# Head 0's input projection in twelve chunks multiplied inside the modulation loop, with an event order of its own for heads 0 and 1

## The chip, the cores and the metric

The kernel runs on the 8 cores of one Trainium2 chip. Every core holds all 768 tokens (256 context, 512 own sequence) of the input, computes 64 of the 512 output rows, and reads all weights itself; there is no communication between cores. The metric is the device time in microseconds of the slowest core.

## The reference, cut to what matters

One layer of a block with two kinds of heads. The layer's input is modulated by six vectors that come from a conditioning vector, projected by `w_in` to eight groups of 1024 columns (8 heads of 128 columns each), and the groups feed eight attention heads and eight gated recurrent heads:

```python
m = adaln(c, w_ada[l], b_ada[l])              # silu(c) @ w_ada + b, six vectors of 2048
sh1, sc1, gt1, sh2, sc2, gt2 = ...
qd, kd, vd, qh, zf, zb, ih, gh = split_projection(modulate(h, sh1, sc1) @ w_in[l])
qd = apply_axial_rope(qd, rope); kd = apply_axial_rope(kd, rope)
o_da = da_output(diff_attend(qd, keys, vals, lam), ...)       # softmax attention, 8 heads
logf_f, k_f = hgrn_gates(zf, lbf)                             # gates of the recurrence,
logf_b, k_b = hgrn_gates(zb, lbb)                             # forward and backward
o_f, _ = hgrn2_chunk_scan(qh, k_f, logf_f, ih, s_fc)
h_new = finish_layer(h, concatenate([o_da, o_hg]), ..., w_out, ln1, w_ff1, w_ff2, ln2)
```

All is float32. The kernel multiplies a float32 matrix as a high and a low part (three products, high x high, high x low, low x high).

## The kernel before, in words

The kernel is written out by hand: each engine has its own program, and semaphores order them. Every weight arrives as a chunk of 128 x 1024 float32 (0.5 MB), is split by ScalarE into its high part (`split_hi`, L1141) and by VectorE into its low part (`split_lo`, L1479), and stands then in one of four ring slots `w2_0` to `w2_3` until TensorE has multiplied it (semaphore `chunk_used`). Chunks land in two buffers `raw0` and `raw1`; the load of chunk n + 2 is issued by SyncE (SP queue) when `split_lo(n)` is done. Each queue does its work strictly in the order of the program.

**The modulation loop.** The first two of the six modulation vectors must be there before anything can be projected. 32 transfers of 1 MB (`wada_early`) land in four buffers `adar0` to `adar3`, and each is split in two halves: 64 halves, n = 0 to 63. Each half goes through the same ring of four slots: ScalarE L1170 (high), VectorE L1561 (low), TensorE L916 (four products; `ada0_done`). Eight halves make a group; behind a group come a row copy on ScalarE (L1164) and a small columns product on TensorE (`columns`, L794, at the fourth half of the next group). Behind every second group VectorE makes modulations of four input tiles (`modulations`, L1548 to L1552, at half slot 4 of 16), GpSimd applies them to four tiles of x (L727), ScalarE and VectorE split each (`x_hi` L1155 at slots 6, 8, 10, 12; `x_lo` L1556 one slot later, semaphore `x_ready`). The x tiles come by the ScalarE queue, four buffers.

**Where head 0 stood in it.** The projections per head are three stripes (ZF 512 tokens wide, ZB and K 768 wide; two chunks each, a chunk is 8 of the 16 input tiles, `project`, L825) and the own products (q, q of the recurrence and output gate of the 64 own tokens, `project_own`, L845). Head 0's own weights came in eight narrower chunks of six blocks (`wsmall`, 128 x 768). Two of them were split behind half 31 and two behind half 47, and multiplied ahead of the next group. The other four and the six stripe chunks were multiplied behind the loop (`FIRST`, L59), where six chunks were loaded into freed buffers of the loop (`IN_PLACE`).

**The heads.** From head 0's last chunks on, TensorE multiplies stripe after stripe, with the next head's own chunks between them (`_order`, L73). Work of a head that isn't projection hangs on twelve events e = 0 to 11, two per stripe chunk: `slot(h, e)` on ScalarE (L1291) and VectorE (L1753), `post(h, e)` on TensorE. They do clamp, gates, a running sum and decay for both directions (L1641, L1663, L1694), the rotation of K (`rope_k`), scores, softmax and the mixing of the head before. `own_copy` and `own_take` on ScalarE and `turn_own` on TensorE bring the own products out of a PSUM bank that the next head's own chunks wait for (`qb_free`). Two accumulators `acc` take turns; their release is `main_free0/1`.

**Late sums.** The other four modulation vectors come from 128 transfers of 0.5 MB (`wada_late`), each one multiply-and-sum on VectorE (`ada_sum`, L1809; SP issues the transfer after next once a sum is done). They are hung on events and own chunks: 6 in head 0, 11 in head 1, 15 in each of heads 2 to 6, and more later.

Of the kernel before, what the change touches and what calls it, by code (L numbers as in the profile page):

```python
# [46 lines left out]
SMALL = KT // 2  # L47
SW = 3 * P
SMALL_CHUNK = 2 * SW
# [15 lines left out]
BIG_CHUNKS = HEADS * BIG  # L65
# [7 lines left out]
def _order():  # L73

    order = []
    for h in range(HEADS):
        after = AFTER_FIRST if h == 0 else AFTER
        stripes = [("stripe", c) for c in range(BIG)]
        for kind, c in FIRST + stripes[4:] if h == 0 else LAST if h == HEADS - 1 else stripes:
            order.append((kind, h, c))  # L80
            if kind == "stripe" and h + 1 < HEADS:
                order += [("own", h + 1, i) for i in range(OWN_CHUNKS) if after[i] == c]
    return order
# [6 lines left out]
BETWEEN = (0, 2, 2, 3)  # L90
STARTED = sum(BETWEEN)

EARLY = sum(BETWEEN[:3]) + RAW_A
IN_PLACE = len(FIRST) - EARLY
# [22 lines left out]
ADA_FIRST = (6, 7, 7, 8, 10, 11)  # L117
ADA_HEAD = (0, 1, 2, 3, 4, 5, 6, 7, 8, 10, 11)
ADA_OWN = (2, 3, 4, 5)
# [3 lines left out]

def ada_turns(h, e):

    return (ADA_FIRST if h == 0 else ADA_LAST if h == HEADS - 1 else ADA_HEAD).count(e)


def ada_own(h, i):

    return int(h > 1 and i in ADA_OWN)


assert sum(ada_turns(h, e) for h in range(HEADS) for e in range(EVENTS)) + sum(ada_own(h, i) for h in range(HEADS) for i in range(OWN_CHUNKS)) + sum(ADA_STEPS.values()) == ADA_TURNS
# [84 lines left out]
def build(nc, xc, xown, small, const, masks, wada_early, wada_late, wsmall, wown, wstream, out):  # L219
# [52 lines left out]
    mkf = nc.alloc_sbuf_tensor_at("mkf", [P, LEVELS + 1, OWN], f32, offset=chain_place)  # L272
# [26 lines left out]
    kf, ee = lf, g1  # L299

# [164 lines left out]
    def ring_at(n):  # L465

        return n + 2 * GROUP * sum(n >= sum(BETWEEN[:g]) for g in range(4))

    def ada_ring_at(n):

        return n + sum(BETWEEN[:n // (2 * GROUP)])

    RING_ORDER = {ada_ring_at(n): ("ada", n) for n in range(HALVES)}
    RING_ORDER.update({ring_at(n): ("chunk", n) for n in range(STARTED + RING_A)})
# [26 lines left out]
    def splits(n):  # L501

        if n < V0:
            return range(STARTED if n == STARTED else min(n + RING_A - 1, V0), min(n + RING_A, V0))
# [9 lines left out]
    def source(n):  # L514

        if n < A_CHUNKS:
            kind, h, c = ORDER[n]
            if kind == "own":
                return wsmall[c] if h == 0 else wown[OWN_CHUNKS * (h - 1) + c]
            return wstream[BIG * h + c]  # L520
        return wstream[BIG_CHUNKS + n - A_CHUNKS]
# [3 lines left out]
    small_numbers = {small_chunk(0, i) for i in range(SMALL)}  # L525

    def slots_of(h, c):

        if h == 0 and c < 4:
            return (6, 7) if c == 3 else ()  # L530
        at = LAST.index(("stripe", c)) if h == HEADS - 1 else c
        return (2 * at, 2 * at + 1)

    def width(n):
        return SMALL_CHUNK if n in small_numbers else CW

    def stripe_done(h, k):

        return big_chunk(h, 2 * k + 1) + 1

    def small_done(h):
        return small_chunk(h, (SMALL if h == 0 else OWN_CHUNKS) - 1) + 1

    def bank_of(h, k):

        s = STRIPES * h + (LAST_ORDER.index(k) if h == HEADS - 1 else k)
        return acc[s % 2], main_free[s % 2], s // 2 + 1
# [48 lines left out]
    with nc.Block() as block:  # L596

        @block.sync
        def _(sp):
# [8 lines left out]
            def load(n):  # L608
                buf, loaded, _ = raw_of(n)
                sp.dma_start(buf[:, 0:width(n)], source(n)).then_inc(loaded, 16)  # L610

            for n in range(RAW_A):
                load(n)
            for t in range(4, ADA_EARLY):
                if t in (20, 28):

                    for n in range(sum(BETWEEN[:t // GROUP]), sum(BETWEEN[:t // GROUP]) + RAW_A):
                        sp.wait_ge(S["lo_ready"], n - RAW_A + 1)
                        load(n)

# [9 lines left out]

            sp.wait_ge(S["x_ready"], KT)
            sp.dma_start(cs[:, :, :], const[:, C_COS:C_MASK].rearrange("p (a n) -> p a n", a=2)).then_inc(S["table_loaded"], 16)
            sp.dma_start(before[:, :], const[:, C_MASK:C_PAIR]).then_inc(S["table_loaded"], 16)
            sp.dma_start(mkf[:, :, :], masks).then_inc(S["mask_loaded"], 16)
# [17 lines left out]
            for n in range(STARTED, A_CHUNKS):  # L652
                for m in splits(n):
                    if EARLY + IN_PLACE + RAW_A <= m + RAW_A < A_CHUNKS:
                        sp.wait_ge(S["lo_ready"], m + 1)
                        load(m + RAW_A)
                kind, h, c = ORDER[n]
                if kind == "own":
                    if ada_own(h, c):
                        ada_next()  # L660
                    continue
                for e in slots_of(h, c):
                    for _ in range(ada_turns(h, e)):
                        ada_next()

# [101 lines left out]
        def _(pe):  # L767
# [45 lines left out]
            def project(h, c, half):  # L813
# [3 lines left out]
                if half == 0:  # L817
                    chunk_ready(n)
                    if j == 0 and turn > 1:

                        pe.wait_ge(free, turn - 1)
                for kk in range(4 * half, 4 * half + 4):
# [9 lines left out]

# [1352 lines left out]
```

## Time and profile before

| what | us |
|---|---|
| median of 2 timed runs (lowest, highest) | 1269.04 (1262.87, 1275.2) |
| the profiled execution's own time | 1262.7 |
| its span, slowest core (core 6) | 1260.8 |
| spans of the eight cores | 1252.9 to 1260.8 |
| mean granted TensorE clock of the cores | 0.943 to 0.948 |
| TensorE matmul busy | 1109.7 (88%) |
| VectorE busy | 989.1 (78%) |
| ScalarE busy | 685.6 (54%) |
| bytes moved | 328.34 MB, mean 260 GB/s |

The busy shares are means over stages with different limits: the modulation loop (to about 140 us), the heads' projections (to about 600 us), the values and the output projection, and the two feed-forward products, which take the second half. All rows below are of core 6; times are from the start of its span. A matmul's mean duration overlaps the next one's, so a group of products is read by its start and its length as a whole.

### The profile page before, as it was taken

Reading aid. Unit: us, or ns where it says so; the run is one execution under the profiler, and the core shown is the slowest. Engines: PE = TensorE matmul, PEld = TensorE weight load, DVE = VectorE, ACT = ScalarE, POOL = GpSimd, SP = SyncE. Lnnn points to the kernel's source line nnn. Section 1 sums busy time; section 2 is a strip of 40 time slices with the busy share of each in tenths; the row PEclk is TensorE's granted clock in tenths of the full one; section 3 lists DMA queues with packets and bytes.
Section 4 is the critical chain, followed back from the end, with each engine's and each line's share of the span. In section 5 each row is a group of like instructions: output and inputs, shape, how many; then the busy total and the mean of one; then the engine's idle time right before and its main releaser. Section 6 shows DMA issues by size and latency. Waiting matters only on the chain.

```text
span 1260.8 us, 15289 instructions; the slowest of 8 cores (1252.9 to 1260.8 us)
## 1 busy us (share of the span) xinstructions
PE 1109.7 (88%) x5424; PEld 850.7 (67%) x5424; DVE 989.1 (78%) x1343; ACT 685.6 (54%) x905; POOL 65.8 (5%) x66
## 2 busy tenths in 40 slices
PE   4777998999999999996999999987789898978785
PEld 1222586888898888885888888855566566655564
DVE  4788657787878878886568766388899999998777
ACT  3776544344353534341466553355677878776664
POOL 0323300000000000000004000000000000010000
PEclk9888899999999999998999999988889998988878
DMA  8999765878887787765334477899999999999992
GB/s 274 321 329 342 234 194 166 260 240 254 247 270 231 250 250 246 249 224 166 118 107 136 135 254 263 276 299 332 326 334 338 328 329 342 331 328 336 335 330 98
DMA packets 87196, 328.34 MB, mean 260 GB/s; under 512 B 9936, under 2 KB 10576, under 8 KB 83024
## 3 DMA queue, kind: packets, MB, share of 16 engines
q1 hardware_dynamic: 84528, 320.53, 77.8%
q10 hardware_dynamic: 2592, 6.82, 1.6%
q8 instruction: 45, 0.74, 0.2%
q14 instruction: 31, 0.25, 0.1%
HBM read 326.78 MB, written 0.52 MB: 260 GB/s over the span
## 4 chain that ended last, share of the span: by engine, by line
DVE 33%; PE 26%; DMA 23%; issue 8%; ACT 5%; DVEq 3%; POOL 1%; ACTq 0%; SPq 0%; POOLq 0%
DVE w L1479 19%; PE sc L969 10%; DMA adab<-wada_late 7%; PE acc L825 5%; DMA rawb<-wstream 5%; DVE adab L1809 4%; DMA raw<-wstream 4%; ACT w L1141 3%; DMA xst<-xc 3%; DMA raw<-wown 3%; PE acc L1030 3%; PE acc L987 2%; DMA raw_ybuf<-wstream 2%; PE tb L810 1%; DVE g L1663 1%
## 5 line engine op out<-in xcount | busy, mean ns | idle before, releaser
L825 PE MATMUL acc<-x,w 128*128 128x512 f32 (+1 forms) x1920 | 372.2, 352 | 2.4 <-DVE w L1479 2.4
L825 PEld LDWEIGHTS acc<-x,w 128*128 128x128 f32 x1920 | 310.1, 190 | 49.9 <-issue 2.7
L1479 DVE TENSOR_TENSOR w<-rawb,w 128x1024 fp32r<-128x1024 f32 x215 | 255.9, 1244 | 26.7 <-ACT w L1141 25.7
L1141 ACT ACTIVATE w<-raw 128x1024 fp32r<-128x1024 f32 (+1 forms) x140 | 146.1, 1048 | 165.8 <-DMA raw<-wstream 100.1
L1141 ACT ACTIVATE w<-rawb 128x1024 fp32r<-128x1024 f32 x215 | 215.5, 1049 | 34.2 <-DMA rawb<-wstream 19.3
L1479 DVE TENSOR_TENSOR w<-raw,w 128x1024 fp32r<-128x1024 f32 (+1 forms) x140 | 168.6, 1214 | 76.9 <-ACT w L1141 76.5
L1809 DVE CUSTOM_DVE_ANT_0 adab<-adab,silrow 128x1024 f32<-128x1024 f32 x128 | 155.8, 1219 | 28.7 <-DMA adab<-wada_late 28.5
L1030 PE MATMUL acc<-w,fhl 128*128 128x512 f32 x508 | 143.5, 428 | 28.3 <-DVE w L1479 26.4
L1096 PE MATMUL sc<-w,uhl 128*128 128x512 f32 x512 | 146.9, 435 | 14.8 <-DVE w L1479 5.9
L1030 PEld LDWEIGHTS acc<-w,fhl 128*128 128x128 f32 x508 | 96.8, 202 | 66.8 <-ACT w L1141 32.3
L1096 PEld LDWEIGHTS sc<-w,uhl 128*128 128x128 f32 x512 | 101.6, 210 | 59.7 <-issue 21.9
L916 PE MATMUL sc<-w,silc 128*4 128x512 f32 x256 | 81.0, 456 | 44.9 <-DVE w L1561 41.8
L1561 DVE TENSOR_TENSOR w<-adar,w 128x1024 fp32r<-128x1024 f32 x64 | 78.3, 1247 | 27.8 <-ACT w L1170 27.5
L916 PEld LDWEIGHTS sc<-w,silc 128*4 128x4 f32 x256 | 20.8, 92 | 100.8 <-issue 64.7
L1170 ACT ACTIVATE w<-adar 128x1024 fp32r<-128x1024 f32 x64 | 64.9, 1050 | 40.3 <-DMA adar<-wada_early 29.5
L845 PE MATMUL qb<-w,x 128*128 128x384 f32 (+1 forms) x312 | 54.5, 317 | 5.7 <-ACT qc L1234 5.7
L845 PEld LDWEIGHTS qb<-w,x 128*128 128x128 f32 x312 | 49.1, 189 | 9.8 <-issue 8.0
L1276 ACT ACTIVATE xs<-tb 64x256 fp32r<-64x256 f32 (+3 forms) x74 | 34.3, 464 | 39.1 <-PE tb L810 38.6
L969 PE MATMUL sc<-dah,xs 128*128 128x512 f32 x192 | 50.3, 398 | 0.0
L969 PE MATMUL sc<-hgh,xs 128*128 128x512 f32 x192 | 46.6, 391 | 0.0
L1356 ACT ACTIVATE w<-sc 128x512 fp32r<-128x512 f32 x32 | 19.1, 597 | 44.6 <-PE sc L969 44.6
L1750 DVE TENSOR_TENSOR w<-sc,w 128x512 fp32r<-128x512 f32 x32 | 22.1, 690 | 23.7 <-ACT w L1356 23.6
(267 smaller groups left out, 1206.8 us busy)
## 6 DMA issues: line engine op xcount, KB each, us to landing
rawb<-wstream SPq DMA_DIRECT2D x222, 512.0 KB, 18.5
adab<-wada_late SPq DMA_DIRECT2D x128, 512.0 KB, 4.6
raw<-wstream SPq DMA_DIRECT2D x95, 512.0 KB, 5.2
adar<-wada_early SPq DMA_DIRECT2D x32, 1024.0 KB, 9.8
raw<-wown SPq DMA_DIRECT2D x41, 512.0 KB, 5.4
raw_ybuf<-wstream SPq DMA_DIRECT2D x16, 512.0 KB, 18.8
raw_mix<-wstream SPq DMA_DIRECT2D x14, 512.0 KB, 18.9
xst<-xc ACTq DMA_DIRECT2D x16, 384.0 KB, 9.5
```

The costliest lines, as they stand in the source:

```text
L825: ins = pe.matmul(bank[:, lo:hi], w2[slot_of(n)][:, w, kk * P:(kk + 1) * P], token_tiles(CK * j + kk, x)[:, lo // P:hi // P, :, :], start= ...
L845: ins = pe.matmul(qb[:, P * (b0 - 3 * t):P * (b1 - 3 * t)], x2[:, t, A0 // P, 1:3, :], w2[slot_of(n)][:, w, P * (b0 - first):P * (b1 - fir ...
L916: ins = pe.matmul(sc[0:4, g % 2 * 512:(g % 2 + 1) * 512], silc4[:, 2 * j + kk, :], w2[ada_ring_at(n) % RING_A][:, w, kk * 512:(kk + 1) * 512],
L969: ins = pe.matmul(bank, slab(i, t, x), maps[a][:, t, :], start=p == 0 and t == 0, stop=p == 2 and t == NT_TILES - 1)
L1030: ins = pe.matmul(acc_all[:, col:col + 512], act, w2[slot_of(n)][:, w, b * 512:(b + 1) * 512], start=first and w == 0, stop=last and w == ...
L1096: ins = pe.matmul(sc[:, 0:512], uhl[:, 2 * i + kk, :, :], w2[slot_of(n)][:, w, kk * 512:(kk + 1) * 512], start=i == 0 and kk == 0 and w == ...
L1141: act.activation(whi(slot)[:, 0:width(n)], buf[:, 0:width(n)], ACT.Copy).then_inc(S["hi_ready"], 1)
L1170: act.activation(whi(ada_ring_at(n) % RING_A), adar[t % 4][:, 2 * half:2 * half + 2, :].rearrange("p k n -> p (k n)"), ACT.Copy).then_inc( ...
L1276: ins = act.activation(unit_place(n, v, t0, t1, into), unit_source(at, t0, t1, rows), ACT.Copy)
L1479: tt(wlo(slot)[:, 0:w], raw_of(n)[0][:, 0:w], w2[slot].bitcast(f32)[:, 0, 0:w], ALU.subtract).then_inc(S["lo_ready"], 1)
L1561: tt(wlo(ada_ring_at(n) % RING_A), adar[t % 4][:, 2 * half:2 * half + 2, :].rearrange("p k n -> p (k n)"), w2[ada_ring_at(n) % RING_A].bit ...
L1809: dve.tensor_tensor_reduce(adab[b][:, :], adab[b][:, :], silrow[:, b * 1024:(b + 1) * 1024], 1.0, 0.0, ALU.mult, ALU.add, madd[:, t:t + 1] ...
```

## The change

Head 0's weights are laid out anew, as twelve full chunks of eight blocks. For each group of four input tiles there is one chunk with the ZF and ZB blocks of four tiles, and two chunks with the own blocks (three each) and the K block of two tiles. Chunk m is split behind half `AFTER_HALF[m]` and multiplied (`project_first`) behind that half's product: chunks 0 to 6 behind halves 27, 31, 35, 43, 47, 51 and 59, chunks 7 to 11 behind the last half. K's results stand in accumulator columns of their own. Their loads go between the `wada_early` transfers: chunks 0 and 1 ahead of transfers 12 and 14, chunks 2 to 7 ahead of 18, 20, 22, 26, 28 and 30; four instead of six go into freed loop buffers. The masks are loaded first of all instead of behind the loop.

Heads 0 and 1 get an order of their own (`SECOND`, `TRANSITION`): behind chunk 11 come head 1's first stripe chunk, three of its own chunks, its second, three own chunks, its third and fourth, four own chunks of head 2, its fifth, two own chunks of head 2, its sixth. Head 0's events 7 to 11 and head 1's 0 to 11 hang on these. Head 0's K is rotated in `rope_first`, ahead of `split_lo(14)`. The late sums of head 0 and some of head 1's (6 and 11 before; now 5 in head 1 alone, `ADA_SECOND`) go to the own chunks of heads 2 to 7, which have one each instead of four per head.

```diff
-AFTER_FIRST = (1, 1, 3, 3, 4, 4)
-FIRST = [("own", 0), ("own", 1), ("own", 2), ("own", 3), ("stripe", 0), ("stripe", 2)]
-FIRST += [("own", 4), ("own", 5), ("own", 6), ("own", 7), ("stripe", 1), ("stripe", 3)]
+GROUPS = 4
+FIRST = 3 * GROUPS
+AFTER_HALF = (27, 31, 35, 43, 47, 51, 59, 63, 63, 63, 63, 63)
+SECOND = [("stripe", 0)] + [("own", i) for i in range(3)] + [("stripe", 1)] + [("own", i) for i in range(3, 6)]
+SECOND += [("stripe", 2), ("stripe", 3), ("next", 0), ("next", 1), ("next", 2), ("next", 3), ("stripe", 4), ("next", 4), ("next", 5), ("stripe", 5)]
...
+AHEAD = RING_A - 1
+STARTED = FIRST + RING_A
+LOOP_FROM = STARTED - AHEAD
+EARLY = 8
+IN_PLACE = FIRST - EARLY
+FIRST_LOADS = {12: 0, 14: 1}
+FIRST_LOADS.update({(AFTER_HALF[n] + 3) // 2 + 3: n + RAW_A for n in range(EARLY - RAW_A)})
+TRANSITION = {("stripe", 1, 0): (), ("own", 1, 1): ((0, 7),), ("own", 1, 2): ((0, 8),), ("stripe", 1, 1): ((0, 9),),
+              ("own", 1, 5): ((0, 10),), ("stripe", 1, 2): ((0, 11), (1, 0)), ("stripe", 1, 3): ((1, 2), (1, 3), (1, 4)),
+              ("own", 2, 0): ((1, 5),), ("own", 2, 2): ((1, 6),), ("stripe", 1, 4): ((1, 7), (1, 8), (1, 9)),
+              ("stripe", 1, 5): ((1, 10), (1, 11))}
...
-ADA_FIRST = (6, 7, 7, 8, 10, 11)
-ADA_OWN = (2, 3, 4, 5)
+ADA_SECOND = {("own", 1, 0), ("own", 1, 3), ("own", 1, 4), ("stripe", 1, 3), ("stripe", 1, 4)}
...
+            def project_first(n):
+                g, part = divmod(n, 3)
+                slot = slot_of(n)
+                chunk_ready(n)
+                if n == 0:
+                    pe.wait_ge(S["silrow_ready"], 1)
+                if part == 0:
+                    for kk in range(4):
+                        k = 4 * g + kk
+                        pe.wait_ge(S["x_ready"], k + 1)
+                        for i, (w, x) in enumerate(PASSES):
+                            first, last = k == 0 and i == 0, k == KT - 1 and i == 2
+                            tiles = token_tiles(k, x)
+                            zf, zb = (w2[slot][:, w, P * b:P * (b + 1)] for b in (kk, 4 + kk))
+                            pe.matmul(acc_all[:, 0:BANK], zf, tiles[:, 0:4, :, :], start=first, stop=last, skip_group_check=True)
+                            pe.matmul(acc_all[:, 1024:1024 + BANK], zb, tiles[:, 0:4, :, :], start=first, stop=last, skip_group_check=True)
+                            ins = pe.matmul(acc_all[:, 1024 + BANK:1024 + NT], zb, tiles[:, 4:6, :, :], start=first, stop=last, skip_group_check=True)
+                else:
+                    for b in range(2):
+                        k = 4 * g + 2 * (part - 1) + b
+                        for w in range(2):
+                            pe.matmul(qb[:, 0:SW], x2[:, k, A0 // P, 1:3, :], w2[slot][:, w, SW * b:SW * (b + 1)],
+                                      start=k == 0 and w == 0, stop=k == KT - 1 and w == 1, skip_group_check=True)
+                        for i, (w, x) in enumerate(PASSES):
+                            tiles, key = token_tiles(k, x), w2[slot][:, w, 2 * SW + P * b:2 * SW + P * (b + 1)]
+                            pe.matmul(K0_X, key, tiles[:, 2:6, :, :], start=k == 0 and i == 0, stop=k == KT - 1 and i == 2, skip_group_check=True)
+                            ins = pe.matmul(K0_CONTEXT, key, tiles[:, 0:2, :, :], start=False, stop=k == KT - 1 and i == 2, skip_group_check=True)
+                ins.then_inc(S["chunk_used"], 1)
...
+                    for m in range(FIRST):
+                        if AFTER_HALF[m] == n < HALVES - 1:
+                            project_first(m)
...
+            for i in range(3):
+                split_hi(late + i)
+                x_hi(KT - 4 + i)
+            x_hi(KT - 1)
+            for m in range(late + 3, FIRST + 1):
+                split_hi(m)
+            gate_chain(0, 0)
+            own_copy(0)
+            split_hi(FIRST + 1)
+            own_take(0)
+            for m in range(FIRST + 2, STARTED):
+                split_hi(m)
...
+            clamp(0, 0)
+            split_lo(FIRST + 1)
+            rope_first()
+            split_lo(FIRST + 2)
+            dve.wait_ge(S["mask_loaded"], 16)
+            dve.tensor_copy(mk[:, :, :], mkf[:, :, :])
+            dve.wait_ge(S["zero_ready"], 2)
+            take_own(0)
+            split_lo(FIRST + 3)
```

## Rows read from the trace of the kernel before

**Rows 1.** The page, busy tenths in 40 equal slices of the span
```profile
PE   4777998999999999996999999987789898978785
DMA  8999765878887787765334477899999999999992
```

**Rows 2.** Windows: us, busy us of each engine (instructions), clock, DMA share, GB/s
```profile
66.00:136.00 70.00, 52.15 (x200) 18.67 (x200) 57.49 (x61) 49.35 (x56) 18.90 (x16) 0.88 1.00 333
140.45:262.29 121.84, 115.34 (x632) 100.18 (x631) 83.40 (x139) 52.41 (x76) 9.41 (x12) 0.97 0.65 205
262.29:320.16 57.87, 56.46 (x325) 49.36 (x324) 48.55 (x85) 24.12 (x36) 0.00 (x0) 1.00 0.80 246
```

**Rows 3.** Timeline of PE in the loop: start us, length us, line, operation, count, idle before
```profile
69.20 1.05 PE L794 MATMUL tb<-pairs,arow 4*128 4x2 f32 x8
...
77.84 4.49 PE L916 MATMUL sc<-w,silc 128*4 128x512 f32 x16 [0.24 <-DVE w L1561]
82.26 1.05 PE L794 MATMUL tb<-pairs,arow 4*128 4x2 f32 x8
...
91.11 6.74 PE L916 MATMUL sc<-w,silc 128*4 128x512 f32 x16 [3.64 <-DVE w L1561]
...
99.44 1.05 PE L794 MATMUL tb<-pairs,arow 4*128 4x2 f32 x8
...
114.05 1.05 PE L794 MATMUL tb<-pairs,arow 4*128 4x2 f32 x8
...
131.31 1.05 PE L794 MATMUL tb<-pairs,arow 4*128 4x2 f32 x8
...
136.57 2.22 PE L916 MATMUL sc<-w,silc 128*4 128x512 f32 x8 [0.92 <-DVE w L1561]
```

**Rows 4.** Timeline of PE behind the loop, heads 0 and 1
```profile
156.10 3.15 PE L845 MATMUL qb<-w,x 128*128 128x384 f32 x16
...
161.17 5.73 PE L825 MATMUL acc<-x,w 128*128 128x512 f32 x24
...
179.19 8.49 PE L825 MATMUL acc<-x,w 128*128 128x512 f32 x48
...
192.14 10.07 PE L825 MATMUL acc<-x,w 128*128 128x512 f32 x48 [2.38 <-DVE w L1479]
203.67 0.88 PE L854 MATMUL qb<-stack,qs 128*128 128x64 f32 x6 [1.47 <-ACT qs L1226]
204.36 5.74 PE L825 MATMUL acc<-x,w 128*128 128x512 f32 x24
211.43 1.19 PE L845 MATMUL qb<-w,x 128*128 128x384 f32 x6 [1.33 <-ACT qc L1234]
...
262.29 5.73 PE L825 MATMUL acc<-x,w 128*128 128x512 f32 x24
```

**Rows 5.** Timeline of DVE: last modulations, last x tile
```profile
141.01 0.15 DVE L1552 COPY sm<-modc 128x1 f32<-128x1 f32 x1
...
152.28 0.96 DVE L1556 TENSOR_TENSOR x<-xst,x 128x768 fp32r<-128x768 f32 x1 [2.10 <-ACT x L1155]
```

**Rows 6.** Load to landing (issues: median us last; chain: start, us); splits (count, busy, mean)
```profile
raw<-wstream SPq DMA_DIRECT2D x95, 512.0 KB, 5.2
...
169.34 3.38 DMA raw<-wstream
...
L1479 DVE TENSOR_TENSOR w<-raw,w 128x1024 fp32r<-128x1024 f32 x24 | 29.1, 1221 | 20.0 <-ACT w L1141 19.8
L1141 ACT ACTIVATE w<-raw 128x1024 fp32r<-128x1024 f32 x23 | 23.9, 1052 | 34.8 <-DMA raw<-wstream 23.8 <-DMA raw<-wown 7.5 <-PE acc L825 3.5
```

**Rows 7.** Windows of PE alone: us, busy us (instructions), granted clock, DMA share, GB/s
```profile
90.00:92.00 2.00, 0.89 (x3) 0.50 1.01 334
96.00:98.00 2.00, 1.71 (x6) 0.89 1.00 347
...
192.00:194.00 2.00, 1.86 (x6) 0.50 0.46 152
```

More of the change, by code:

```diff
@@ L73, in _order @@
 def _order():
[L75 to L79, printed above, removed]
+    order = [("first", 0, i) for i in range(FIRST)]
+    order += [("own", 2, c) if kind == "next" else (kind, 1, c) for kind, c in SECOND]
+    for h in range(2, HEADS):
+        for kind, c in LAST if h == HEADS - 1 else [("stripe", c) for c in range(BIG)]:
             order.append((kind, h, c))
-            if kind == "stripe" and h + 1 < HEADS:
-                order += [("own", h + 1, i) for i in range(OWN_CHUNKS) if after[i] == c]
+            if h + 1 < HEADS:
+                order += [("own", h + 1, i) for i in range(OWN_CHUNKS) if AFTER[i] == c]
     return order
@@ L114, with events_of, late_sums @@
 ADA_TURNS = 128
-ADA_FIRST = (6, 7, 7, 8, 10, 11)
 ADA_HEAD = (0, 1, 2, 3, 4, 5, 6, 7, 8, 10, 11)
-ADA_OWN = (2, 3, 4, 5)
+ADA_SECOND = {("own", 1, 0), ("own", 1, 3), ("own", 1, 4), ("stripe", 1, 3), ("stripe", 1, 4)}
 ADA_LAST = tuple(e for e in (0, 1, 2, 3, 4, 5, 7, 8) for _ in range(2))
 ADA_STEPS = {m: 2 if m > 12 else 1 for m in range(3, KT)}
+def events_of(n):
+    kind, h, c = ORDER[n]
+    if ORDER[n] in TRANSITION:
+        return TRANSITION[ORDER[n]]
+    if kind == "own":
+        return ()
+    at = LAST.index(("stripe", c)) if h == HEADS - 1 else c
+    return ((h, 2 * at), (h, 2 * at + 1))
+def late_sums(n):
+    kind, h, c = ORDER[n]
+    if kind == "own" and h > 1:
+        return 1
+    return int(ORDER[n] in ADA_SECOND)
 def ada_turns(h, e):
[L126 to L134, printed above, removed]
+    return 0 if h < 2 else (ADA_LAST if h == HEADS - 1 else ADA_HEAD).count(e)
+assert sum(late_sums(n) + sum(ada_turns(h, e) for h, e in events_of(n)) for n in range(LOOP_FROM, A_CHUNKS)) + sum(ADA_STEPS.values()) == ADA_TURNS
 X_MOD, X_HI, X_LO = 4, (6, 8, 10, 12), (7, 9, 11, 13)
@@ L299, in build @@
     kf, ee = lf, g1
+    mkf = nc.alloc_sbuf_tensor_at("mkf", [P, LEVELS + 1, OWN], f32, offset=da_place + 5 * HO * 4)
+    kf0 = daf[:, 0:3, HO // 2:HO]
+    rope0 = [hgf[:, 2 * i:2 * i + 2, HO // 2:HO] for i in range(2)]
     cur[0] = start_place
@@ L465, in ring_at @@
     def ring_at(n):
-        return n + 2 * GROUP * sum(n >= sum(BETWEEN[:g]) for g in range(4))
+        return n + (AFTER_HALF[n] + 1 if n < FIRST else HALVES)
     def ada_ring_at(n):
-        return n + sum(BETWEEN[:n // (2 * GROUP)])
+        return n + sum(a < n for a in AFTER_HALF)
     RING_ORDER = {ada_ring_at(n): ("ada", n) for n in range(HALVES)}
-    RING_ORDER.update({ring_at(n): ("chunk", n) for n in range(STARTED + RING_A)})
+    RING_ORDER.update({ring_at(n): ("chunk", n) for n in range(STARTED)})
     def wait_ring(eng, at):
@@ L922, in _ @@
                         columns(g - 1)
+                    for m in range(FIRST):
+                        if AFTER_HALF[m] == n < HALVES - 1:
+                            project_first(m)
             columns(HALVES // GROUP - 1)
-            pe.wait_ge(S["silrow_ready"], 1)
-            for kind, h, c in ORDER[sum(BETWEEN[:3]):]:
+            for kind, h, c in ORDER[AFTER_HALF.index(HALVES - 1):]:
+                if kind == "first":
+                    project_first(c)
+                    continue
                 if kind == "own":
                     project_own(h, c)
-                    if h == 0 and c == SMALL - 1:
-                        turn_own(0)
+                    if (h, c) == (2, 1):
+                        mixed_maps(0)
                     continue
@@ L1765, in slot @@
                 if h < HEADS - 1:
-                    if e == 6:
+                    if e == 6 and h > 0:
                         clamp(h, 0)
@@ L1829, in _ @@
                         ada_sum()
+                for _ in range(late_sums(n)):
+                    ada_sum()
             last = HEADS - 1
```

214 lines of the change are left out of this document (108 added, 106 removed).

## The prediction

> **What bounds the kernel now.** I read the page's slices first: TensorE fills only part of the first four slices, which lie under the modulation loop, while the DMA engines are nearly full there; from the fifth slice to the middle of the span TensorE is the full one [rows 1]. The windows sharpen this: in 70 us inside the loop TensorE works 52.2 us, VectorE 57.5 us and ScalarE 49.4 us; in a plain head of the projection stage it works 56.5 of 57.9 us while VectorE has 48.6 us of work; between the loop and head 2 it works 115.3 of 121.8 us [rows 2]. So TensorE work taken out of the projection stage is worth its whole length, if it can be put where TensorE idles. The PE timeline of the loop tells where that is: the large gap (3.6 us ahead of 91.11) stands behind the columns product at 82.26, where VectorE, GpSimd and ScalarE make the first x tile of a group of four; elsewhere the gaps are about half a microsecond per half [rows 3]. The timeline behind the loop gives the price of each product and the marks that I count from: last half done at 138.8 (136.57 + 2.22), head 2 begins at 262.29 [rows 3, 4].
>
> **Moved: head 0's products.** A ZF chunk (8 input tiles) costs 5.73, a ZB or K chunk 8.49, sixteen own products of 384 columns 3.15 [rows 4]. The new ZF+ZB chunk holds four tiles of each: (5.73 + 8.49) / 2 = 7.1. The new own+K chunk holds two tiles: 8.49 / 4 + 4 x 3.15 / 16 = 2.9. Four and eight of them: 51.6 us. Chunks 0 to 6 go into the loop (3 x 7.1 + 4 x 2.9 = 32.9 us), where two pairs of own chunks (8 products each) go out; 7 to 11 stay behind it: 7.1 + 4 x 2.9 = 18.7.
>
> **What the loop gets longer by.** The ring has four slots. Behind a ZF+ZB chunk only three halves can be prepared; the fourth waits until TensorE has finished it. Three halves last 1.1 us each on TensorE (16 products 4.49 [rows 3]), so TensorE runs without a gap, but the loop moves at its pace, not at VectorE's. From half 27's columns product on (ends 70.25) it must do 7.1 + 4.49 + 2.9 + 4.49 + 1.05 = 20.0 until the next columns product ends; before, that was 83.31 - 70.25 = 13.1: +7.0. Then comes the chain columns, modulations, GpSimd, x tiles, whose 17 us (83.31 to 100.49) do not change: chunk 2 (2.9) lies in the 3.6 us gap, hidden; uncovered it would cost 2.9. Chunk 3 opens the same stretch again: 20.0 against 115.10 - 100.49 = 14.6: +5.4. Chunk 5 is hidden like chunk 2. Chunk 6 and the last four halves: 7.1 + 4.49 = 11.6 against 138.79 - 132.36 = 6.4: +5.2. Sum 17.6 us. The DMA engines get 8 loads of 0.524 MB and the masks (0.23 MB) ahead of the last half, instead of four of 0.393 and two of 0.524: +1.8 MB, 5.4 us at the 333 GB/s of [rows 2]; they lie inside the 17.6, apart from what comes before half 28 (0.5 MB, up to 1.5 us; I take 0.5, a third, since four buffers of 1 MB stand between loads and splits). The SP queue is not held up: each new load waits for a chunk split several halves earlier.
>
> **Behind the loop.** I call M the end of modulations(3), 141.2 before [rows 5]. Before, M to head 2 is 121.1 us. After, TensorE starts chunk 7 one split later (1.2), has 18.7 for chunks 7 to 11, then head 1. A head's period is 57.9, with one wait of 1.3 in head 1; the six own chunks of head 2 that are still inside it are part of the period, the six of head 1 come on top (6 x 1.1: 1.19 less the overlap with the next product [rows 4]), and head 0's turn_own 0.9 too: 57.9 - 1.3 + 6.6 + 0.9 = 64.1. Sum without waits: 84.0. Now the waits. split_hi(8) is queued on ScalarE behind x_hi(12), which waits for GpSimd: chunk 8 is late by 1.4. The last x tile is ready 12.0 behind M (153.2 - 141.2 [rows 5]); chunk 9 needs it at M + 13.7 (1.2 + 2.9 + 1.4 + 2.9 + three tiles of 1.8), so nothing. own_copy(0) on ScalarE waits for chunk 11 (M + 21.3), and split_hi(13) is behind it; then rope_first and take_own(0) stand ahead of the splits 14 and 15 on VectorE, some 3.3 and 1.8 us: chunk 15 is late by 1.4. From there it is the two raw buffers: the load of n + 2 waits for split_lo(n), so two chunks take one landing, one split on ScalarE and one on VectorE, 4.2 + 1.05 + 1.22 = 6.5 us [rows 6]. I take 4.2 between 3.4 (a load alone) and 5.2 (the median). The order is stripe, own x 3, stripe, own x 3: an own chunk feeds TensorE for only 1.1 us, so chunks 16, 19 and 20 are late by 2.4, 1.5 and 2.5. Then two wide chunks (17 us) let the ring fill. Waits together 9.2, and the stretch is 93.2: 27.9 shorter. With landings of 3.4 it is 2.4 less, of 5.2 about 3 more.
>
> The clock: a gap of 2.4 us before (ahead of 192.14) was followed by a granted clock of 0.50 and a wide chunk of 10.07 instead of 8.49 [rows 4, 7]. I take the same for chunk 20: 1.6. The Trainium skill ("TensorE: Matmul & The Clock Gate", "The HAM clock gate") has it that idleness puts the array at half rate and sustained work gives the full rate back. By that rule chunk 16 loses its first part too, some 1.7 more; the chain of loads behind it hides this, so the sum stays.
>
> **Late sums.** Head 0's and head 1's turns go to the own chunks of heads 2 to 7: two more per head in heads 2 to 6, 2 x 1.3 us on VectorE, which goes from 48.6 to 51.2 of 57.9 us [rows 2]. TensorE's work covers them: 0. If the cover were gone, 2.6 x 5 = 13 us. In the shortened stretch VectorE has 26 splits (31.7), 11 sums (14.3), x tiles (4.4) and two heads' other work (2 x 14.7, from 48.6 less 27 x 1.25): 80 of 93 us, so it just fits. The stages behind the heads are not touched; their loads start with their products and shift along.
>
> **Sum.** 27.9 - 17.6 - 0.5 - 1.6 = 8.2 us. The profiled execution took 1262.7 us (span 1260.8), the lower of the two timed runs 1262.9, their median 1269.0; I reckon against 1262.7: 1254.5, say 1255.
>
> **Rivals.**
> - The loop hides the products (chance 0.2): its end moves only with the 1.8 MB, 5.4 us. For it: the DMA engines are full throughout. Against: only three halves run ahead of a 7.1 us product. 27.9 - 5.4 - 1.6 = 20.9: 1242.
> - Half clock in the products (0.17), the slower side. In the loop the granted clock falls to 0.5 after each x gap and is 0.5 at 90 to 92 us [rows 7]. If chunks 0, 3 and 6 start in such a stretch and do half their work there, each costs 3.6 more: 1255 + 10.7 = 1266; all of it, 1276. It decides from 8.2 / 3 = 2.7 us per product. Against: before, the clock is back from 96 to 98 us on, some 3 us ahead of where chunk 3 begins. The Trainium skill ("TensorE: Matmul & The Clock Gate", "HAM oscillation — how this bites in real kernels") says that short bursts between waits run at half rate each time; by that rule the 2.9 us chunks inside the x gaps would rather keep the clock up, and bursts of own chunks behind the loop lose it.
> - VectorE or the loads bind head 1 (0.15): pairs of chunks take 7.5 to 8 us, the events press together, and 8 us more are lost: 1263.
> - The added sums show in heads 2 to 6 (0.05): up to 13 us, 1268.
> - The forecast as above: 0.43; its own range 1249 to 1260.
>
> **Numbers.** 2% is about what a measurement of this kernel can tell from no change. Faster than 1237.5 needs the first rival with short landings besides: 0.08. Over 1288 needs two of the slower ones at full price: 0.04. The rest, 0.88, is within 2%. The range 1240 to 1271 takes in the first rival and the slower ones at their stated prices, but not the clock at full price or a loop without any stall.
>
> **What would show it.** The last half's product should end near 157 (138.8 + 18.1), with TensorE gapless from each ZF+ZB chunk to the next columns product; near 145 speaks for the first rival. The chunks 0, 3 and 6 at 7.1 us each, or 10 and more at half clock. Head 2's first stripe near 254. Gaps of 1 to 2.5 us ahead of chunks 15, 16, 19 and 20, ended by ScalarE behind a raw load. Periods of 57.9 us from head 2 on. I am wrong if the loop ends elsewhere by over 5 us, or if heads 2 to 6 lengthen.

## The result and the profile after

The change makes the kernel slower: a median of 1290.1 us over 11 runs (1285.7 to 1297.0) against 1266.5 us over 10 runs of the kernel before, a ratio of 1.019 (95% interval 1.016 to 1.023). The forecast was 1255 in a range of 1240 to 1271. In some executions the cores of one die show a lower granted clock and take longer; the ratios and marks below leave such cores out. The profiled execution took 1291.0 us, the span of its slowest core, core 5, is 1289.1. The rows of after below are of that core.

The page first. TensorE's tenths in the first slices are up (4, 7, 8, 9 where [rows 1] have 4, 7, 7, 7). Slices 5 to 8, behind the loop, are at 8 and 7, with a granted clock of 0.8 in three of them (the middle line), and slices 13 to 19, in the heads, have 8s and a 7 where [rows 1] have only 9s:

```profile
PE   4789887899998989897999999989688888978875
...
PEclk9899888998999999999999999989699989999888
DMA  8999734577787877776424459889999999999992
```

The windows of after: 70 us in the loop, from the last columns product to head 2, and head 2 (columns as in [rows 2]):

```profile
66.00:136.00 70.00, 61.93 (x287) 35.58 (x287) 51.06 (x55) 42.35 (x48) 17.72 (x16) 0.95 0.99 327
...
152.70:264.04 111.34, 94.11 (x474) 81.56 (x475) 70.69 (x115) 49.64 (x72) 10.91 (x12) 0.88 0.50 165
264.04:326.53 62.49, 59.62 (x324) 52.24 (x324) 50.10 (x87) 24.34 (x37) 0.00 (x0) 0.95 0.74 236
```

Against [rows 2] the loop does more (61.9 busy instead of 52.2), the stretch behind it is shorter by 10 us though it holds 21 us less TensorE work, and a plain head is longer by 4.6 us.

To see where the time goes, the same marks were read in the PE timelines of all eight cores and averaged (us):

| | before | after | difference |
|---|---|---|---|
| last columns product starts | 140.8 | 152.7 | +11.9 |
| from there to head 2 (its own products are turned) | 121.1 | 113.1 | -8.0 |
| five periods, heads 2 to 6 | 5 x 57.1 | 5 x 61.6 | +22.1 |
| from head 7 to the values' first product | 68.4 | 67.4 | -1.0 |
| values' first product | 616.0 | 641.1 | +25.1 |

The forecast had +18.1 for the first line, -26.3 for the second and 0 for the third. The sums hung on heads 2 to 6 cost 22 us (the experiments below show that it is the sums), and what the change does up to head 2 costs 4 us more where it was to bring 8.

**The loop.** Timeline of PE in after:

```profile
65.37 1.05 PE L811 MATMUL tb<-pairs,arow 4*128 4x2 f32 x8
...
73.48 3.87 PE L970 MATMUL sc<-w,silc 128*4 128x512 f32 x16
77.33 0.59 PE L876 MATMUL qb<-w,x 128*128 128x384 f32 x2
...
80.19 3.86 PE L970 MATMUL sc<-w,silc 128*4 128x512 f32 x16
83.97 1.05 PE L811 MATMUL tb<-pairs,arow 4*128 4x2 f32 x8
...
93.19 1.09 PE L970 MATMUL sc<-w,silc 128*4 128x512 f32 x4 [2.40 <-DVE w L1624]
95.19 3.23 PE L970 MATMUL sc<-w,silc 128*4 128x512 f32 x8 [0.92 <-DVE w L1624]
...
101.51 1.05 PE L811 MATMUL tb<-pairs,arow 4*128 4x2 f32 x8
...
146.50 3.87 PE L970 MATMUL sc<-w,silc 128*4 128x512 f32 x16
151.04 1.05 PE L811 MATMUL tb<-pairs,arow 4*128 4x2 f32 x8 [0.68 <-ACT arow L1224]
```

The ZF+ZB chunk runs from 66.42 to 73.48 (7.1 us), the own+K chunk from 77.33 to 80.19 (2.9), with no gap up to the columns product at 83.97; both prices and the missing gap are the forecast's. The step from the end of one columns product to the end of the next takes 85.02 - 66.42 = 18.6 us, not 20.0: four halves take 3.87 where [rows 3] had 4.49. The next stretch, from 83.97 to 101.51, is 17.5 (17.2 in [rows 3]), with chunk 2 inside; what is left of the x gap is 2.4 us.

**Behind it.** Timeline of PE, the idle time before each in brackets:

```profile
154.01 0.98 PE L876 MATMUL qb<-w,x 128*128 128x384 f32 x2 [1.93 <-DVE w L1542]
...
185.57 1.18 PE L894 MATMUL qb<-w,x 128*128 128x256 f32 x6 [2.01 <-DVE w L1542]
188.20 8.16 PE L846 MATMUL acc<-x,w 128*128 128x512 f32 x24 [1.45 <-issue]
...
200.14 1.94 PE L894 MATMUL qb<-w,x 128*128 128x256 f32 x6 [1.74 <-DVE w L1542]
203.01 6.28 PE L846 MATMUL acc<-x,w 128*128 128x512 f32 x24 [0.94 <-DVE w L1542]
213.51 1.20 PE L903 MATMUL qb<-stack,qs 128*128 128x64 f32 x6 [4.22 <-ACT qs L1285]
214.47 9.88 PE L846 MATMUL acc<-x,w 128*128 128x512 f32 x48
...
241.75 10.01 PE L846 MATMUL acc<-x,w 128*128 128x512 f32 x48 [3.20 <-DVE g L1720]
```

The gaps ahead of chunks 15, 16, 19 and 20 are there (2.0, 1.5, 1.7, 0.9; forecast 1.4, 2.4, 1.5, 2.5). Two larger ones weren't foreseen: 4.2 us ahead of head 1's `turn_own`, 3.2 ahead of a stripe that waits for `clamp`. And chunk 16 takes 8.16 us, where the same 24 products took 5.73 before [rows 4]. The 24 products of 6.28 are the first half of chunk 20, 12 of 512 and 12 of 256 columns: half of a stripe chunk that takes 8.49 [rows 4], so 4.25 at the full clock.

**Head 2 and on.** The rows of DVE and of PE at one place of head 2:

```profile
284.86 1.23 DVE L1888 CUSTOM_DVE_ANT_0 adab<-adab,silrow 128x1024 f32<-128x1024 f32 x1 [1.32 <-DMA adab<-wada_late]
...
290.69 1.22 DVE L1888 CUSTOM_DVE_ANT_0 adab<-adab,silrow 128x1024 f32<-128x1024 f32 x1 [0.92 <-DMA adab<-wada_late]
...
292.08 0.31 DVE L1708 TENSOR_SCALAR dmat<-stack,sm,coef 128x64 f32<-128x64 f32 x1
294.07 1.23 DVE L1888 CUSTOM_DVE_ANT_0 adab<-adab,silrow 128x1024 f32<-128x1024 f32 x1 [1.69 <-DMA adab<-wada_late]
```

```profile
292.44 2.83 PE L921 MATMUL tb<-dmat,g 128*128 128x64 f32 x12 [2.49 <-DVE dmat L1708]
295.03 2.05 PE L894 MATMUL qb<-w,x 128*128 128x256 f32 x6
```

VectorE's sums wait for their transfers, the mixing matrix `dmat` queued behind them is late, TensorE waits 2.5 us for it, and its next products take nearly twice the time they took before (1.55 and 1.19 for the same two groups). The waits of core 5 over heads 2 to 6 say how often:

```profile
DVE adab L1888 <- DMA adab<-wada_late: 29.8, 25, 2.9
...
PE tb L921 <- DVE dmat L1708: 15.4, 5, 3.8
```

In the same five heads of before, on the same core, the sums waited 10.3 us in all, at most 1.2 at once, and TensorE never for `dmat`:

```profile
DVE adab L1809 <- DMA adab<-wada_late: 10.3, 17, 1.2
```

From issue to landing the late weights and the own chunks take 4.8 us (median) in after:

```profile
adab<-wada_late SPq DMA_DIRECT2D x128, 512.0 KB, 4.8
...
raw<-wown SPq DMA_DIRECT2D x42, 512.0 KB, 4.8
```

The windows of these five heads on core 5, before and after, show both parts of the loss. TensorE's products are the same (a few records are missing) and take 13.7 us more at a granted clock of 0.95 instead of 1.00, and its idle time grows by 12.7 us:

```profile
263.16:549.14 285.98, 282.11 (x1613) 246.72 (x1612) 239.05 (x417) 120.29 (x180) 0.00 (x0) 1.00 0.76 250
263.35:575.74 312.39, 295.80 (x1610) 259.42 (x1611) 249.70 (x435) 120.73 (x180) 0.00 (x0) 0.95 0.77 243
```

### The profile page after: what moved, and what is told of

It reads as the page before. It is cut to its first block, busy times and chain, and to the rows that moved or that the text cites. A ratio compares the mean times of both kernels' runs of the same rounds, so it can differ in the third digit from the quotient of the medians.

```text
span 1289.1 us, 15279 instructions; the slowest of 8 cores (1274.8 to 1289.1 us)
## 1 busy us (share of the span) xinstructions
PE 1126.7 (87%) x5424; PEld 870.8 (68%) x5424; DVE 988.6 (77%) x1341; ACT 683.7 (53%) x903; POOL 67.4 (5%) x66
## 4 chain that ended last, share of the span: by engine, by line
PE 39%; DVE 30%; DMA 18%; ACT 7%; DVEq 3%; issue 2%; ACTq 0%; SPq 0%
DVE w L1542 18%; PE acc L846 10%; PE sc L1028 9%; DMA adab<-wada_late 6%; ACT w L1201 4%; DVE adab L1888 4%; PE acc L1090 3%; DMA adar<-wada_early 3%; DMA rawb<-wstream 3%; PE sc L970 2%; PE acc L1047 2%; DMA raw<-wstream 2%; DMA raw_xo<-wstream 1%; DMA raw_mix<-wstream 1%; DVE w L1624 1%
## 5 line engine op out<-in xcount | busy, mean ns | idle before, releaser
L846 PE MATMUL acc<-x,w 128*128 128x512 f32 (+1 forms) x1680 | 335.8, 359 | 5.6 <-DVE g L1720 3.2
L846 PEld LDWEIGHTS acc<-x,w 128*128 128x128 f32 x1680 | 279.4, 196 | 49.7 <-issue 6.5
L1201 ACT ACTIVATE w<-raw 128x1024 fp32r<-128x1024 f32 x140 | 146.4, 1053 | 185.2 <-DMA raw<-wstream 79.8
L1542 DVE TENSOR_TENSOR w<-raw,w 128x1024 fp32r<-128x1024 f32 x140 | 170.6, 1221 | 80.6 <-ACT w L1201 80.4
L970 PE MATMUL sc<-w,silc 128*4 128x512 f32 x256 | 72.2, 424 | 33.6 <-DVE w L1624 32.9
L970 PEld LDWEIGHTS sc<-w,silc 128*4 128x4 f32 x256 | 20.8, 88 | 80.6 <-issue 44.4
L1028 PEld LDWEIGHTS sc<-hgh,xs 128*128 128x128 f32 x192 | 36.1, 194 | 7.0
```

Of the source, the lines that this page charges most:

```text
L846: ins = pe.matmul(bank[:, lo:hi], w2[slot_of(n)][:, w, kk * P:(kk + 1) * P], token_tiles(CK * j + kk, x)[:, lo // P:hi // P, :, :], start= ...
L970: ins = pe.matmul(sc[0:4, g % 2 * 512:(g % 2 + 1) * 512], silc4[:, 2 * j + kk, :], w2[ada_ring_at(n) % RING_A][:, w, kk * 512:(kk + 1) * 512],
L1028: ins = pe.matmul(bank, slab(i, t, x), maps[a][:, t, :], start=p == 0 and t == 0, stop=p == 2 and t == NT_TILES - 1)
L1201: act.activation(whi(slot), buf[:, :], ACT.Copy).then_inc(S["hi_ready"], 1)
L1542: tt(wlo(slot), raw_of(n)[0][:, :], w2[slot].bitcast(f32)[:, 0, :], ALU.subtract).then_inc(S["lo_ready"], 1)
```

## The experiments

Theory: most of the loss is the two added sums per head, by VectorE's waits for landings in two buffers. Rivals: the shifted order of the heads' events, VectorE's work itself, or transfers that the sums slow. For the stretch behind the loop: loads that land late, or the program order of the engines. Periods and stretches are means over the eight cores. The runs were made on several chips, and ratios compare kernels on one chip. The marks have an offset between chips: on the chip of the first four experiments the last columns product of a kernel with the loop of before came at 143.4 and 144.9 us instead of 140.8 to 141.6, and from the values' first product to the end it took, with the same sums in the values stage, 645 to 646 us instead of 640 to 642. So marks are compared on one chip where two such runs exist.

**The sums, from both sides.** In the first run the kernel after gives the sums on its own chunks 0 and 1 back: 12 of them run in the values stage. In the second the kernel before gets only the change's distribution of sums.

```diff
 # in the kernel after
-ADA_STEPS = {m: 2 if m > 12 else 1 for m in range(3, KT)}
+ADA_STEPS = {m: 2 for m in range(3, KT + 1)}
...
-        return 1
+        return int(c > 1)
 # in the kernel before
-ADA_OWN = (2, 3, 4, 5)
+ADA_OWN = (0, 1, 2, 3, 4, 5)
+ADA_SECOND = (1, 3, 5, 7, 10)
...
```

> The changed kernel, but the twelve late sums that it gave to the first two own chunks of heads 2 to 7 stand in the values stage instead (two per step). Seen so far: heads 2 to 6 last 62.5 us each in the changed kernel and 57.7 before, five times 4.8. Theory S (the added sums lengthen the heads): the periods of heads 2 to 6 fall back to 57 to 58.5 us and the start of the values stage comes 22 to 28 us earlier; the values stage may give back up to 12 x 1.3 = 16 us, so the whole is 1262 to 1280. Theory T (the new order of heads 0 and 1, or the loop, is what costs): the periods stay near 62 and the whole near 1290.

> The kernel before with only the distribution of the late sums taken from the change: none in head 0, five in head 1, six instead of four on the own chunks of each of heads 2 to 7. Theory S: heads 2 to 6 last 62 us each, less up to 5 us that heads 0 and 1 gain: 1280 to 1290. Theory T: the time of before, 1258 to 1266.

Measured: without the added sums the period falls from 61.6 to 56.8 us and the ratio from 1.019 to 1.002 (0.998 to 1.006). It isn't lower because the values stage, which has 12 sums more, takes about 5 us longer (650.6 against 645.0 to 646.0 in the other three runs on this chip, from its first product to the end), and the stages up to head 2 are still those of the change. Its values begin 20.8 us earlier than those of after, a little less than the 22 to 28 expected. Only the sums added to the kernel before: periods of 60.7 instead of 57.1 (62 was expected), ratio 1.009 (1.004 to 1.015). Heads 0 and 1 have 12 sums less, and the stretch from the last columns product to head 2 is 115.6 us instead of 121.1. So neither the moved products nor the event order is needed for the loss in the heads: it comes and goes with the sums.

**A third buffer for the late weights**, in the kernel after and in the kernel before. It lies in memory that is free until the values stage; SP issues each load one sum earlier.

```diff
+THREE = 111
+LATE_BUF = [t % 3 if t < THREE else (t - THREE) % 2 for t in range(ADA_TURNS)]
+LATE_NEXT = {max(s for s in range(t) if LATE_BUF[s] == LATE_BUF[t]): t for t in range(3, ADA_TURNS)}
...
+    adab.append(nc.alloc_sbuf_tensor_at("adab2", [P, D // 2], f32, offset=spare_place))
```

> The changed kernel with a third buffer for the late weights (in space that is idle until the last head), so that a transfer has two sums' time to land instead of one; work and bytes unchanged. Theory S1 (VectorE waits in its queue for landings: 29.8 us in heads 2 to 6 against 10.3 before): these waits fall below 5 us, periods fall to 57.5 to 59.5, the wait for the mixing matrix in the last head (7.6 us) shrinks too: 1258 to 1272. Theory S2 (VectorE's own added work of 2.6 us per head does it): periods stay at 61 to 62 and the whole at 1283 to 1292.

> The kernel before with the same third buffer. Under S1 its heads 2 to 6 have nearly nothing to gain (TensorE works 56.5 to 57.9 of 57.9 us), but the last head, which waits 8.6 us for the mixing matrix behind sixteen sums, has: 1250 to 1260. Under S2 the time of before, 1260 to 1266.

Measured: after, ratio 0.995 (0.991 to 0.999), periods 57.9; before, 0.993 (0.987 to 0.998), periods 56.4. The waits of the kernel after with three buffers, over heads 2 to 6 of core 5:

```profile
PE tb L926 <- DVE dmat L1713: 3.6, 4, 1.6
...
DVE adab L1894 <- DMA adab<-wada_late: 2.1, 4, 0.7
```

The same 17 sums per head, the same bytes: the waits of the sums fall from 29.8 to 2.1 us, and the period by 3.6. So most of the loss isn't the bytes, nor the 1.2 us of a sum. With two buffers the added sums cost 4.4 us per head (61.6 against 57.1), with three 1.5 (57.9 against 56.4): 2.9 hang on the landings. The other 1.5 should come of the sums themselves, if sums taken away remove it:

> The changed kernel with the third buffer and the twelve late sums moved on to the values stage. If the periods of heads 2 to 6 are long only by landings (theory S1), they are here as with the third buffer alone, 57.9; if VectorE's own work has a share (S2), they fall to those of the kernel before with the third buffer, 56.4, and the values stage gives back about 8 us as it did without the buffer: ratio 0.99 to 1.00 either way.

They do: with 12 sums in the values stage and three buffers the periods are 56.4, and core 5's waits name neither the sums nor `dmat` in heads 2 to 6. A sum taken away takes its transfer with it, so whether the 1.5 are VectorE's work or the bytes is not shown. Here too the sums are paid behind the heads: ratio 1.001 (0.996 to 1.006).

**The best mixture**: the kernel before with the sums out of heads 0 and 1 and three buffers, but head 0's products where they were.

> The kernel before with the change's distribution of the late sums and the third buffer. Without the buffer this distribution made the periods 60.7 instead of 57.1. S1: they come down to 57 to 58 and the whole to 0.990 to 1.000 of the kernel before; S2: they stay over 60, ratio 1.005 or more.

Measured: ratio 0.990 (0.985 to 0.995), a median of 1254.2 us beside 1265.2 for the kernel before on that chip: faster than both kernels. It isn't told from the kernel before with three buffers alone (0.987 to 0.998). The run also prices the moved products and the new order together, since apart from them it is the kernel after with three buffers. On the same chip the run before this one (three buffers, 12 sums in the values stage) is the nearest partner: its last columns product is at 153.4 against 141.6, head 2 at 267.6 against 258.8, the stretch between them 114.2 against 117.2. The pair with two buffers on the other chip (the first two experiments, which differ by these 12 sums too) says the same: 154.5 against 143.4, and 113.1 against 115.6. Head 0's 32.9 us of products went into the loop and 3.15 us of own products came out of it, a net 30 us; the loop's end was delayed by 11 to 12 us and the stretch became 2.5 to 3.0 us shorter. No run separates the products from the new order.

**Do late landings make the stretch long?** The kernel after with three buffers, in which the loads of chunks 14 to 20 carry 8 of their 1024 columns (the rest of each chunk's weights is not loaded, so what these chunks add to the result is left out).

```diff
-                sp.dma_start(buf[:, :], source(n)).then_inc(loaded, 16)
+                few = 8 if 14 <= n < 21 else CW
+                sp.dma_start(buf[:, 0:few], source(n)[:, 0:few]).then_inc(loaded, 16)
```

> The changed kernel with the third buffer, and the loads of chunks 14 to 20 (head 1's own chunks and its second and third stripe chunk) carry 8 of their 1024 columns; the splits take what lies in the buffer, so this part of the output is not the reference's. All else is as it was. From the last columns product of the loop to head 2 the changed kernel takes 113 us and the one with the third buffer 115 (means of the eight cores), where the prediction had 97. Theory L (two buffers for chunks: own chunks feed TensorE for only 1.1 us, so it waits for landings): 8 to 12 us less, 103 to 107, and the mean clock in the stretch rises. Theory O (it waits for things in the order of the programs: own_copy(1) behind a split, clamp(1, 0), the x tiles): less than 3 us, 112 or more.

The stretch is 111.5 us, 3.3 shorter than the 114.8 with full loads on the chip of the first experiments and 2.7 shorter than the 114.2 on this one. The gap ahead of chunk 16 (1.45 in after) is gone, the others stand where they stood (PE, core 5):

```profile
188.72 1.18 PE L900 MATMUL qb<-w,x 128*128 128x256 f32 x6 [2.01 <-DVE w L1548]
200.86 1.19 PE L900 MATMUL qb<-w,x 128*128 128x256 f32 x6 [1.69 <-DVE w L1548]
203.74 5.93 PE L852 MATMUL acc<-x,w 128*128 128x512 f32 x24 [1.69 <-DVE w L1548]
215.22 1.54 PE L909 MATMUL qb<-stack,qs 128*128 128x64 f32 x6 [5.55 <-ACT qs L1291]
...
245.39 11.33 PE L852 MATMUL acc<-x,w 128*128 128x512 f32 x48 [4.06 <-DVE g L1726]
```

The loads in this stretch landed sooner, as their group says, full ones from chunk 21 on among them (in after the median is 4.8):

```profile
DMA to landing us min/median/max: 1.5/2.2/5.1
```

So the landing time isn't what makes chunks 15, 19 and 20 late: halving it left their gaps. On all eight cores they stay (2.0; 1.0 to 1.8; 1.7 us), and on all eight the gap ahead of chunk 16 vanishes, so that one was a landing's. A load is issued when VectorE has done the split two chunks earlier, and that split stands in line with the heads' other work. The gap of 5.55 is another matter: ScalarE stands there 5.17 us at a full-size load of a later chunk, and this run doesn't test it.

**Two mends of that order.** The first turns head 1's own products one event later (5 instead of 4) and splits chunk 7 ahead of the last row copy and modulations. The second also moves event (1, 6) one chunk ahead and `split_lo(15)` ahead of `take_own(0)`.

```diff
 # first
-                    if e == 4:
+                    if e == 5:
...
+            split_lo(late)
 # second, besides
-              ("own", 2, 0): ((1, 5),), ("own", 2, 2): ((1, 6),), ...
+              ("own", 2, 0): ((1, 5),), ("own", 2, 1): ((1, 6),), ...
```

> The changed kernel with the third buffer and two orders altered: turn_own(1) half a chunk later (event 5 instead of 4; TensorE waited 4.2 us there for own_copy(1)), and chunk 7 split ahead of the last row copy and modulations (TensorE waited 0.7 + 1.9 us there, and ran chunk 7 at half clock, 5.3 instead of 2.9 us). Theory O: the stretch from the last columns product to head 2 shrinks by 5 to 9 us, the whole by as much: ratio to the kernel before 0.988 to 0.992. Theory L: the time saved is waited for at the next landing, 0 to 3 us: ratio 0.993 to 0.996.

> The kernel a_tuned with two more orders altered: head 1's first clamp one own chunk earlier (TensorE waited 3.3 us for it ahead of head 1's fifth stripe chunk and then ran at half clock), and VectorE's split of chunk 15 ahead of take_own(0) (TensorE waited 2.0 us there). Theory O (TensorE waits for the order of the other engines' programs): from the last columns product to head 2, 108.1 us falls by 4 to 7, to 101 to 104; ratio to the kernel before 0.990 to 0.995. Theory P (the stretch has too little TensorE work over its VectorE and ScalarE work, a wait removed comes back at the next place): 0 to 2 us less, ratio 0.995 to 0.998.

The first brings the stretch to 108.1 us, from 114.2 on the same chip (114.8 on the other), inside the 5 to 9 us expected; the ratio is 0.997 (0.992 to 1.002), which doesn't tell it from that of three buffers alone and isn't the 0.988 to 0.992 expected with it. The second keeps 108.9, ratio 0.998 (0.996 to 1.000). Chunk 15 no longer waits and the wait for `clamp` is gone, but the time comes back at the next places (PE, core 5):

```profile
184.16 1.19 PE L899 MATMUL qb<-w,x 128*128 128x256 f32 x6 [0.34 <-DVE w L1549]
188.42 7.29 PE L851 MATMUL acc<-x,w 128*128 128x512 f32 x24 [3.07 <-issue]
200.30 1.17 PE L899 MATMUL qb<-w,x 128*128 128x256 f32 x6 [2.55 <-DVE w L1549]
...
260.64 1.54 PE L908 MATMUL qb<-stack,qs 128*128 128x64 f32 x6 [5.91 <-ACT qs L1292]
```

So the first pair of waits could be priced, and the second could not: taken away, they moved on. These runs suggest that TensorE has too little work here beside the other engines' ordered work; which chain of the two engines carries it was not isolated.

**One product back out of the loop.** Chunk 6 (7.1 us) behind the last half, with three buffers.

```diff
-AFTER_HALF = (27, 31, 35, 43, 47, 51, 59, 63, 63, 63, 63, 63)
+AFTER_HALF = (27, 31, 35, 43, 47, 51, 63, 63, 63, 63, 63, 63)
```

> The changed kernel with the third buffer, and chunk 6 (ZF and ZB of tiles 8 to 11) multiplied behind the loop instead of behind half 59. Theory R (a 7.1 us product in the loop costs what exceeds the three halves that the ring holds): the last stretch of the loop, 13.4 us between the starts of the last two columns products, falls to about 8.5 as in the kernel before, and the stretch to head 2 grows by up to 7.1, so head 2 begins 0 to 3 us later than with chunk 6 in the loop (115 us behind the last columns product become 118 to 122). If the loop were bound by transfers instead, its last stretch would stay at 12 to 13 us.

This is a single run (1285.6 us), read on cores 0 to 3 in every kernel compared. Against the kernel after with three buffers the last stretch between columns products falls from 13.7 to 7.6 us, and the stretch behind grows from 115.2 to 119.6 (+4.4). Against the run with three buffers and 12 sums in the values stage it is 13.1 to 7.6 and 115.1 to 119.6. Chunk 6 costs 1.0 to 1.7 us more in the loop than behind it. The term of 5.2 for it in the loop was about right; what it frees behind the loop is 4.4 to 4.5, not 7.1. Head 2 begins 0.4 to 2.3 us earlier with chunk 6 behind the loop, where 0 to 3 us later was expected. The three runs are on three chips and chunk 6 was taken out in one alone, so the difference is no more than a sign.

## Why the prediction was wrong

**Late sums: the failed step.** "TensorE's work covers them: 0" is wrong. VectorE's load was right (forecast 51.2 per head, measured 50.1) and said nothing of the loss. Two more sums per head cost 4.4 us per head, more than the 2.6 that was called the price without any cover: 2.9 by landings in two buffers (they are gone with a third), 1.5 by the sums themselves. The forecast gave this rival 0.05 and at most 13 us; it is 22. Two things were missed. A transfer lands 4.8 us (median) after its issue and a sum takes 1.2, so one buffer serves a sum every 6.0 us, two buffers 17 sums in 17 x 6.0 / 2 = 51 of 57.9 us, an estimate for sums that are spaced evenly. They sit on own chunks instead, three or four within 10 us. And VectorE works in order: its wait for a landing makes `dmat` late, and TensorE pays a wait and then half clock. Of the 26.4 us that five heads grew on core 5, 13.7 are busy time and 12.7 idle time.

**The stretch behind the loop: wrong in size.** The products without waits were forecast at 84.0, the waits at 9.2, the clock at 1.6: 94.8. On core 5 the window of 111.3 us holds 94.1 busy and 17.2 idle. Five groups ran much longer than at full clock: chunk 7 (5.3 instead of 2.9), chunk 16 (8.16 instead of 5.73), the first half of chunk 20 (6.28 instead of 4.25), the two of 9.88 and 10.01 (instead of 8.49), together 9.8. Two small ones, of 1.94 and 1.20 (instead of 1.18 and 0.78), add 1.2. The products without these 11.0 are 83.1, near the forecast. So the waits were 8 us too small and the clock 9. The four waits for chunks 15, 16, 19 and 20 come to 6.1, forecast 7.8; the missing ones are `turn_own(1)` (4.2), `clamp` (3.2), `dmat` (0.9), `turn_own(2)` (1.2). For the first: `own_copy(1)` stands on ScalarE behind a split that waits 4.2 us for its load. The forecast counted waits for weights alone and none for the heads' other work. For chunk 15 it had the right cause, `take_own(0)` ahead of the split on VectorE: with the split moved ahead, the gap fell from 2.0 to 0.34. For the other three it gave landing and two splits in 6.5 us per pair. With the small loads (2.2 us to land instead of 4.2, so 4.5 per pair) chunk 16 no longer waited, while chunks 19 and 20 did, so for these two the cause was wrong.

The forecast named chunk 16's half clock and called it hidden by the chain of loads behind it. That chain showed only ahead of chunk 16 itself, and the 2.4 us stood on the path. The Trainium skill ("TensorE: Matmul & The Clock Gate", "HAM oscillation — how this bites in real kernels") has it that short bursts of matmuls between longer waits each start at half rate. By that rule the stretch should have been priced for more than one slow group, and the trace agrees in this: seven slow groups, and a granted clock of 0.88 in the window. It differs in that the large slow groups here are longer than the waits ahead of them (8.16 us behind waits of 2.01 and 1.45).

Most of the 8.0 us that the stretch did get shorter isn't due to the products. The sums taken out of heads 0 and 1 alone shorten it from 121.1 to 115.6 with two buffers, and from 121.4 to 117.2 with three (each pair most likely on two chips). The products and the new order give the other 2.5 to 3.0, where the forecast had 26.3.

**The loop: right in mechanism, too large by 6.** Every stretch with a ZF+ZB chunk grew, the others didn't: +5.5, +3.7 and +4.5 against the forecast's 7.0, 5.4 and 5.2, and +0.1 and +0.4. TensorE runs from product to columns product as said, with no gap but one of 0.68 us, ahead of the last columns product. The mis-sized term is the four halves of 4.49 us: with the products in between, the clock in the loop is 0.95 instead of 0.88 and four halves take 3.87. The first rival (the loop hides them) is refuted. The extra early transfers (+0.5) came out as -2.3: the first columns products are earlier, as two loads of 0.39 MB no longer stand ahead of the loop, 0.23 MB of masks in their place. The sizes fit (0.56 MB at 333 GB/s is 1.7 us), but no run tested it.

**The rivals.** Half clock in the products of the loop did not happen (7.1 us each). "VectorE or the loads bind head 1", 8 us more, comes nearest for the stretch, though neither is busy enough to bind (70.7 of 111 us where the forecast had 80 of 93; 165 GB/s). What is left is the order of their programs, which is argued and not isolated. The added sums were the decisive rival and had the smallest chance.

## What to carry to other kernels

Work added to an engine that is 84% busy in order costs nothing only if none of it waits: price what is queued behind it, and count how often a buffer can turn (issue to landing, plus use) against how often it is asked to. Moving TensorE work into a stage where it idles can give back far less than its length on the other side: the stretch with little TensorE work filled with waits for the other engines' ordered work, and with half clock behind them. Price such a move from both sides: here a net 30 us of products left the stretch, which became 2.5 to 3 us shorter, and the loop 11 to 12 us longer.

## What was not expected of the hardware

One more buffer of 0.5 MB took 0.75% (0.2 to 1.3%) off the kernel before, though its sums waited only 10.3 us in five heads and its TensorE is busy for 282.1 of 286.0 us there on core 5. Between the two profiles 5 x 0.7 us of gain lie in heads 2 to 6 and 6.0 us in head 7 (68.4 to 62.4 us from its own products to the values), which has 18 sums instead of 15. But the two profiles seem to be of two chips (on the second, the kernel before never took less than 1269.0 us), and their whole spans are nearly equal (1260.8 and 1260.5): the loop and what follows the values took 7.3 us more in the second. So only the ratio, taken on one chip, gives the whole gain.

Behind gaps of 1.5 to 2.5 us groups of products ran at half clock: 2.83 us for a group of 1.55 behind a gap of 2.49, 8.16 for one of 5.73 behind gaps of 2.01 and 1.45, and in the loop 3.23 for eight products, behind gaps of 2.40 and 0.92, where sixteen take 3.87 at full clock. The granted clock there, in windows of core 5 (the number before the last two):

```profile
95.00:97.00 2.00, 1.81 (x5) 0.54 (x6) 1.58 (x3) 2.00 (x3) 0.00 (x0) 0.50 1.03 322
188.00:190.00 2.00, 1.80 (x4) 1.49 (x5) 1.25 (x3) 0.93 (x1) 0.00 (x0) 0.50 0.52 109
292.40:294.40 2.00, 1.96 (x9) 1.96 (x10) 0.33 (x1) 0.88 (x1) 0.00 (x0) 0.51 1.00 342
```

Not every such gap did this: in after the group right behind the gap of 2.01 us still took 1.18, and in the kernel before the groups behind gaps of 1.33 and 1.47 us took 1.19 and 0.88, the 24 products behind the latter 5.74 [rows 4].
